# Late modulation rows and a second copy of x: requests moved from SyncE to GpSimd

**Profile.** How to read it: one execution, slowest core, us unless ns; L and a number is a source line. 1 busy time by engine, 2 the same in 40 slices (tenths; PEclk the granted TensorE clock), 3 DMA queues, 4 the chain that set the end, 5 groups by cost and what they waited for, 6 DMA issues and landing times.

```text
span 2437.8 us, 31110 instructions
## 1 busy us (share of the span) xinstructions
PE 2283.7 (94%) x12442; PEld 1829.6 (75%) x12442; DVE 1343.2 (55%) x2090; ACT 975.7 (40%) x1593; POOL 163.1 (7%) x124
## 2 busy tenths in 40 slices
PE   3999999998998989999998999999999899999997
PEld 2788787765787768888876578888888657888885
DVE  8566687687676345443455644444454564444345
ACT  3455465444326542332454543222234454322222
POOL 0000000000100100000133010000011302000002
PEclk8989999998999999999999999999999999999998
DMA  6223524642445222222221112222222102222222
GB/s 250 104 95 122 183 93 152 189 142 61 146 132 187 83 84 95 96 96 100 98 94 59 38 44 96 102 96 95 95 96 101 45 27 78 95 95 95 100 97 80
DMA packets 117615, 252.26 MB, mean 103 GB/s; under 512 B 45088, under 2 KB 49952, under 8 KB 116704
## 3 DMA queue, kind: packets, MB, share of 16 engines
q1 hardware_dynamic: 108320, 234.02, 28.2%
q10 hardware_dynamic: 9152, 16.26, 1.9%
HBM read 225.07 MB, written 25.17 MB: 103 GB/s over the span
## 4 chain that ended last, share of the span: by engine, by line
PE 79%; DVE 9%; ACT 4%; DMA 4%; issue 3%; SPq 1%; POOL 0%; ACTq 0%; DVEq 0%
PE bank L1379 19%; PE bank L1381 19%; PE bank L1380 19%; PE bank L995 4%; PE bank L1540 2%; DMA raw<-in_s_qkvx 2%; DVE cacc L2228 2%; PE bank L1260 2%; PE bank L1553 1%; PE bank L994 1%; DMA modw<-in_w_mod 1%; PE bank L1090 1%; PE bank L1091 1%; PE bank L1092 1%; PE bank L1297 1%
## 5 line engine op out<-in xcount | busy, mean ns | idle before, releaser
L1880 ACT ACTIVATE whi<-raw 128x1024 fp32r<-128x1024 f32 (+1 forms) x268 | 278.6, 1041 | 910.1 <-PE bank L1381 901.2
L1379 PE MATMUL bank<-ahi,whi 128*128 128x512 f32 x1152 | 454.4, 394 | 9.2 <-DVE alo L2681 6.3
L1380 PE MATMUL bank<-alo,whi 128*128 128x512 f32 x1152 | 450.1, 391 | 0.0
L1381 PE MATMUL bank<-ahi,wlo 128*128 128x512 f32 x1152 | 450.0, 391 | 0.0
L2567 DVE TENSOR_TENSOR wlo<-raw,whi 128x1024 fp32r<-128x1024 f32 (+1 forms) x268 | 327.5, 1222 | 137.8 <-ACT whi L1880 137.4
L1379 PE MATMUL bank<-bhi,whi 128*128 128x512 f32 x736 | 286.6, 389 | 0.0
L1381 PE MATMUL bank<-bhi,wlo 128*128 128x512 f32 x736 | 286.3, 389 | 0.0
L1380 PE MATMUL bank<-blo,whi 128*128 128x512 f32 x736 | 286.3, 389 | 0.0
L1379 PEld LDWEIGHTS bank<-ahi,whi 128*128 128x128 f32 x1152 | 217.6, 189 | 59.7 <-issue 10.8
L1380 PEld LDWEIGHTS bank<-alo,whi 128*128 128x128 f32 x1152 | 217.8, 189 | 45.8 <-issue 1.4
L1381 PEld LDWEIGHTS bank<-ahi,wlo 128*128 128x128 f32 x1152 | 217.4, 189 | 45.5
(11 more groups left out here) (435 smaller groups left out, 3655.9 us busy)
## 6 DMA issues: line engine op xcount, KB each, us to landing
raw<-in_s_gu SPq DMA_DIRECT2D x88, 512.0 KB, 3.2
raw<-in_s_qkvx SPq DMA_DIRECT2D x34, 512.0 KB, 4.5
late_modw<-in_w_mod SPq DMA_DIRECT2D x32, 512.0 KB, 3.5
raw<-in_s_up SPq DMA_DIRECT2D x32, 512.0 KB, 3.2
raw<-in_s_down SPq DMA_DIRECT2D x32, 512.0 KB, 3.2
raw<-in_s_dn SPq DMA_DIRECT2D x32, 512.0 KB, 3.2
raw<-in_s_win SPq DMA_DIRECT2D x24, 512.0 KB, 3.2
raw<-in_s_zg SPq DMA_DIRECT2D x16, 512.0 KB, 3.5
```

The costliest lines, as they stand in the source:

```text
L1379: pe.matmul(out, w_hi, x_hi, start=start, stop=False)
L1380: pe.matmul(out, w_hi, x_lo, start=False, stop=False)
L1381: return pe.matmul(out, w_lo, x_hi, start=False, stop=stop)
L1880: act.activation(whi[u % 2][:, 0:width[u + 2] * P], raw[u % 2][:, 0:width[u + 2] * P], ACT.Identity).then_inc(hi_ready, 1)
```

**Timings so far.**

- time, median of 3 runs: 2438.49 us (2435.98 to 2439.2)
- span of the profiled execution: 2437.8 us
- TensorE matmul (PE) busy: 2283.7 us (94%)
- VectorE (DVE) busy: 1343.2 us (55%)
- ScalarE (ACT) busy: 975.7 us (40%)
- GpSimd (POOL) busy: 163.1 us (7%)
- queue q1, hardware_dynamic: 234.02 MB
- late_modw<-in_w_mod, 32 issues of 512 KB: 3.5 us to landing
- raw<-in_s_qkvx, 34 issues of 512 KB: 4.5 us to landing

**Computes.**

```python
# first block (c, c_ctx: condition vectors; ctx: 256 prefix tokens; x: 512 tokens)
mod_lat = (silu(c) @ w_mod + b_mod)          # 6 * 1024 values
mod_ctx = silu(c_ctx) @ w_mod + b_mod
sh1, sc1, g1, sh2, sc2, g2 = split(mod_lat, 6)
sh1c, sc1c, ... = split(mod_ctx, 6)
p_lat = modulate(rmsnorm(x, norm1_g), sh1, sc1) @ w_in
p_ctx = modulate(rmsnorm(ctx, norm1_g), sh1c, sc1c) @ w_in
y_lat, y_ctx = token_mixers(p_lat, p_ctx, ...)   # SSD and gated DeltaNet scans
x = x + g1 * (y_lat @ w_out)
x = x + g2 * sq_relu_mlp(modulate(rmsnorm(x, norm2_g), sh2, sc2), w_mlp1, w_mlp2)
# second block: two layers of attention, pooling and gated mixing, each with a gated MLP
```

**Modification.** SyncE's program loses the late rows and the second copy of x; GpSimd's gets both, with the same waits. The four semaphores `mod_loaded` then count only the late rows (a new set `early_loaded` counts the early ones and is used again for `at_stored`), so `late_loaded` counts from one less, and `z_loaded` takes two other semaphores.

```diff
+        early_loaded = [sem(f"early_loaded{s}") for s in range(4)]
...
         def late_loaded(m):
-            return 16 * ((m - 16) // 4 + 2)
+            return 16 * ((m - 16) // 4 + 1)
...
-        z_loaded, z_loaded_0 = mod_loaded[0:2], 144
+        z_loaded, z_loaded_0 = (c_loaded, x_loaded), 16
...
-        at_stored = [sem(f"at_stored{s}") for s in range(4)]
+        at_stored, at_stored_0 = early_loaded, 16
...
                         if j == 1:
                             sp_.dma_start(wsm[:, :], a["w_small"]).then_inc(small_loaded, 16)
                             sp_.dma_start(cb[:, :], a["cb"]).then_inc(small_loaded, 16)
-                        for m in late_mods(j):
-                            if m == 16:
-                                sp_.wait_ge(lo_out, 2 * KB)
-                            elif m >= 20:
-                                sp_.wait_ge(mod_summed, m - 19)
-                            sp_.dma_start(late_modw[m % 4][:, :], a["w_mod"][m]).then_inc(mod_loaded[m % 4], 16)
...
             sp_.dma_start(v3(gate, KB), zg_dram[0:KB].rearrange("b p n -> p b n")).then_inc(back_loaded, 16)
-            sp_.wait_ge(r_ready, 20)
-            sp_.wait_ge(o_full, 16)
-            sp_.dma_start(v3(xr, KB), a["xt"].rearrange("p (b t) -> p b t", b=KB)[:, :, CTX:TOK]).then_inc(xr_loaded, 16)
             for job, j in tail[2:]:
                 tail_load(job, j)
...
             m.then_inc(pads_ready, 1)
 
+            pool.wait_ge(lo_out, 2 * KB)
+            for m in range(16, 48):
+                if m >= 20:
+                    pool.wait_ge(mod_summed, m - 19)
+                pool.dma_start(late_modw[m % 4][:, :], a["w_mod"][m]).then_inc(mod_loaded[m % 4], 16)
+
             pool.wait_ge(unit_done, JOB["wout"].u0)
...
                 pool.tensor_tensor(blk(yfm, b), blk(yfm, b), rsy[b // 4][:, :], ALU.mult).then_inc(yn_ready, 1)
+            pool.wait_ge(r_ready, 20)
+            pool.wait_ge(o_full, 16)
+            pool.dma_start(v3(xr, KB), a["xt"].rearrange("p (b t) -> p b t", b=KB)[:, :, CTX:TOK]).then_inc(xr_loaded, 16)
```

More of the change, by code:

```diff
@@ L677, in early_mods @@
                 lo, hi = EARLY[gr]
-                sp_.dma_start(v3(modw, 16)[:, lo:hi], a["w_mod"][lo:hi].rearrange("u p n -> p u n")).then_inc(mod_loaded[gr], 16)
+                sp_.dma_start(v3(modw, 16)[:, lo:hi], a["w_mod"][lo:hi].rearrange("u p n -> p u n")).then_inc(early_loaded[gr], 16)
             for gr in range(3):
@@ L740, in load_diagonals @@
                     for s in (d, d + 2):
-                        sp_.wait_ge(at_stored[s], 16 * (c + 1))
+                        sp_.wait_ge(at_stored[s], at_stored_0 + 16 * (c + 1))
                 for q in (d, d + 2):
@@ L766, in _ @@
                     for s in range(4):
-                        sp_.wait_ge(at_stored[s], 16 * 6)
+                        sp_.wait_ge(at_stored[s], at_stored_0 + 16 * 6)
                     for s in range(2):
@@ L2156, in _ @@
             for m in range(16):
-                dve.wait_ge(mod_loaded[early_group(m)], 16)
+                dve.wait_ge(early_loaded[early_group(m)], 16)
                 for v in range(2):
@@ L2294, in pair_masks @@
                     if i >= 2:
-                        dve.wait_ge(at_stored[slot], 16 * (i // 2))
+                        dve.wait_ge(at_stored[slot], at_stored_0 + 16 * (i // 2))
                     dve.tensor_tensor(AT1[slot][:, :], bank[2][:, :], DEC[slot][:, :], ALU.mult).then_inc(at_ready, 1)
@@ L2336, in inverse_steps @@
                     for s in range(4):
-                        dve.wait_ge(at_stored[s], 16 * 6)
+                        dve.wait_ge(at_stored[s], at_stored_0 + 16 * 6)
                 elif n == 16:
```

**Outcome.** Run time went down by 1.3%.

| | before | after |
|---|---|---|
| median | 2438.84 us (2435.98 to 2443.76, 4 runs) | 2411.86 us (2404.56 to 2413.18, 4 runs) |
| ratio | | 0.9871, interval 0.9851 to 0.989 |
| span of the profiled execution | 2437.8 us | 2411.4 us |

The kernel is faster by 1.3%, 1.1 to 1.5 by the interval. The ratio is an estimate from the runs and not the quotient of the two medians, which differ by 27.0 us or 1.1%. The two spans differ by 26.4 us, and the parts of this study are measured against them.

The account below looks back on a forecast made before the run. TensorE was meant to set the projection's pace, but SyncE's waits made weight blocks late. About 12 us of idle time, 3 us of clock and zero for x sum to 15 us: 2423 us, 2409 to 2436 in 8 cases of 10.

Parts of the forecast that it names:

- The cause: Projection of 34 weight blocks: blocks stand behind SyncE's waits for late modulation rows, 201.6 us in 26 waits and once 19.5 us.
- No cost on GpSimd's side: Late rows: GpSimd's request may cost more to issue, but four slots give a row two to three blocks of time.
- The way to 2455 us: Rows from GpSimd land late, VectorE stalls some 1 us at each of 32, eating 15 us, adding 17; slower: 0.06.
- about 12 us can come back: Projection: TensorE's 19.3 us idle in three 50 us stretches returns, except the 7.1 us wait for VectorE's gate arithmetic.
- The clock term: Projection: fewer gaps lift part of the low granted clock (0.90, 0.97, 1.00 in three stretches), 3 us of roughly 6.
- The term put at zero: Second copy of x: requesting it later gains nothing, as it was not visibly delaying weight blocks; 0 us.

**Why the forecast was right in direction and cause and too small in size.**

The forecast was 2423 us, 15 us less than before; 2411.86 us was measured, 27 us less. It lay inside the range of 2409 to 2436, but the gain was 1.7 times what was summed by the medians, and twice by the ratio (1.3% for 0.6%).

**The cause: right.** The forecast said that the weight blocks were late because SyncE's in-order program held them behind waits that belonged to the modulation rows. With the rows left on SyncE and its own queue, only three blocks later in its program, the kernel took 2412.16 us. With the rows alone moved to GpSimd it took 2415.49 us. With the rows on GpSimd but the bare waits left in SyncE's program it took 2426.92 us, and the projection (the 34 `qkvx` weight blocks, first to last product), which takes 323.9 us before and 299.2 after, took 318.9. So the main cause of the measured outcome is these waits, 19.7 of the projection's 24.7 us, and not a second engine or queue. Where the other 5.0 us lie stays open. The Trainium skill, in "DMA: Bandwidth & Descriptors", section "Issuing engines are not separate DMA queues", says that starting transfers from several engines at once saves only the sequencer's time to start them, usually small beside the transfer itself. These runs agree, since one issuing engine does nearly as well as two (a projection of 300.5 against 299.2 us). What the change saved was not time to start transfers (0.33 us a row on SyncE) but 201.6 us of waits in front of weight blocks.

**No cost on GpSimd's side: right.** GpSimd's requests took 0.53 us each and landed in 3.9 us (0.33 and 3.5 from SyncE before), and VectorE did not stand before any of the 32 row sums. The way to 2455 us, rows that come too late for VectorE, did not happen: GpSimd waited 190.6 us for free buffers, so the rows came well ahead.

**The failed step: "about 12 us can come back".** This is the term of TensorE's idle time, taken as 19.3 us in three stretches less 7.1 us for the gate arithmetic, "another cause" that "should mostly stay". It was the same cause. ScalarE stood 10.17 us before a split, for a late weight block, and its part of the gates came behind that in its program. After the change the wait for the gates was 1.9 us, and so it was with the rows alone moved, and with the rows on SyncE three blocks later. The idle time of the whole projection fell from 22.8 to 3.4 us, so the term was 19.4 us and not 12; 5.2 us of the difference are the gates, the rest small gaps outside the three stretches, which cover 150 of the projection's 323.9 us.

**The clock term: right kind, too small.** The forecast took 3 us, half of what it saw in the three stretches, as time that the low clock would give back. The 1681 matmuls of the projection were busy 301.5 us before and 296.2 after, 5.3 us less, at a mean granted clock of 0.96 and 0.98. The four other kernels fall in line: 296.2 us with the rows alone moved and 297.5 with the rows three blocks later on SyncE, both at 0.98 with 3.4 us of idle time; 302.5 at 0.96 with the bare waits left (16.8 us idle) and 305.2 at 0.95 with x alone moved (21.5 us idle). So the mean clock of the projection was 0.95 or 0.96 in the three kernels with 17 to 23 us of idle time and 0.98 in the three with 3.4 us. It does not follow the gaps stretch for stretch: after the change it was 0.93 between 150 and 200 us, where TensorE had no gap. That the gaps cause the lower clock was not tested apart from them.

**The term put at zero: wrong.** The forecast gave the second copy of x nothing, "not delaying weight blocks by anything that I can see". Its request stood in front of the third `wout` block: that block was requested at 760.72, landed 10.25 us later behind 2 MB of x, and ScalarE waited 4.1 us for it. With x alone moved to GpSimd the stage from the last scan product to the first product with normalised activations took 116.4 us instead of 120.8, and the kernel 2436.32 us, ratio 0.9986 (0.9972 to 0.9999). With the rows alone moved that stage kept its 120.9 us. On TensorE the 4.6 us that the stage lost by the change are mostly busy time: 103.0 us before, 99.7 after the change and 100.0 with x alone moved, at granted clocks of 0.93, 0.97 and 0.96, beside 17.8, 16.5 and 16.4 us of idle time. The waits of that stage in the kernel before would have shown the 4.1 us.

The sum with the measured terms: 19.4 us of idle time, 5.3 us of busy time, 4.6 us of the output stage, less 2.9 us that other stages gave back, is 26.4 us, the difference of the two spans.

**What to carry to other kernels.**

In an in-order program that asks for transfers, a wait holds up whatever stands behind it: read what each wait holds up, and either put the waiting request later, where its buffer is already free, or on a sequencer with nothing else to fetch. Moving the rows' requests three blocks later in the same program (2412.16 us) did as well, within the noise, as moving them alone to GpSimd (2415.49 us). When summing such a gain, do not set aside an idle gap that names another releaser before following that releaser back: behind a late weight block the work of other chains on the same engine is late too, and the gap can close with the rest, as the wait for the gates did (7.1 to 1.9 us).

**What the runs showed of the hardware that was not expected.**

- A 512 KB row requested by GpSimd went by the queue listed as software_dynamic, took 0.53 us to request and 3.9 us to land; by SyncE in the kernel before it took 0.33 us and 3.5 us (medians of 32). The landing depends on more than the requester: it was 4.2 and 5.3 us in the two other kernels with the rows on GpSimd, and 5.3 us with the rows requested by SyncE three blocks later, each right behind a weight block. After the change, with such transfers beside the weight blocks TensorE was busy in all of the 150 us from 150 to 300 us.
- A 512 KB block requested 0.7 us behind a 2 MB transfer by the same engine landed after 10.25 us, where the 16 blocks of that job took 3.3 us (median).
- Bare waits on SyncE, with no request of their own behind them, lengthened the projection by 19.7 us.
- In the output stage 413 matmuls were busy 103.0 us at a mean granted clock of 0.93 and 99.7 us at 0.97; in the kernel before, a stretch of 10 us with a clock of 0.67 came right behind one in which TensorE had been busy for 5.93 us, and the two other kernels with x on SyncE show the same (0.68 behind 6.0 us).
